# The input projection in pairs of 16-bit floats, with each weight block's power-of-two scale found on the chip

**Profile.** How to read it: one execution, slowest core, us unless ns; L and a number is a source line. 1 busy time by engine, 2 the same in 40 slices (tenths; PEclk the granted TensorE clock), 3 DMA queues, 4 the chain that set the end, 5 groups by cost and what they waited for, 6 DMA issues and landing times.

```text
span 1975.0 us, 32721 instructions
## 1 busy us (share of the span) xinstructions
PE 1839.5 (93%) x11988; PEld 1525.0 (77%) x11988; DVE 1106.6 (56%) x2236; ACT 761.0 (39%) x1333; POOL 109.4 (6%) x183
## 2 busy tenths in 40 slices
PE   5979999999999999998699999999999999999987
PEld 3868888888887878787599986679666976696676
DVE  4535554544465565656654458763677357646742
ACT  3534555545554545454422234431223113312321
POOL 3110101001010101010000000000000000000011
PEclk9989999999999999998799999999999999999999
DMA  6140512323231404033243221111111111111121
GB/s 219 31 127 23 155 44 79 119 56 132 58 99 35 121 11 133 21 112 135 78 133 111 80 63 33 53 40 45 43 53 35 51 44 53 34 53 43 46 70 63
DMA packets 153967, 144.82 MB, mean 73 GB/s; under 512 B 8008, under 2 KB 134066, under 8 KB 153888
## 3 DMA queue, kind: packets, MB, share of 16 engines
q1 hardware_dynamic: 135296, 78.29, 14.3%
q0 software_dynamic: 18592, 65.46, 9.4%
HBM read 112.61 MB, written 31.11 MB: 73 GB/s over the span
## 4 chain that ended last, share of the span: by engine, by line
PE 78%; DVE 8%; issue 6%; ACT 5%; DMA 3%; POOL 0%; DVEq 0%; ACTq 0%; SPq 0%; POOLq 0%
PE bank L717 45%; PE psS L717 17%; PE psO L717 10%; PE psT L905 2%; DMA gate<-gate_scr 2%; ACT pT_h L1084 1%; PE bank L777 1%; DVE m_a L1782 1%; DVE m_b L1782 1%; ACT sc L1269 0%; PE psT L901 0%; DVE o_l L1477 0%; PE psT L717 0%; PE psT L746 0%; DMA x_tm<-in_x_prompt 0%
## 5 line engine op out<-in xcount | busy, mean ns | idle before, releaser
L717 PE MATMUL bank<-xn_hi,w_h 128*128 128x364 f32 (+1 forms) x952 | 326.8, 343 | 18.5 <-DVE xn_lo L1477 11.7
L717 PE MATMUL bank<-xn_lo,w_h 128*128 128x364 f32 (+1 forms) x952 | 315.5, 331 | 0.0
L717 PE MATMUL bank<-xn_hi,w_l 128*128 128x364 f32 (+1 forms) x952 | 315.2, 331 | 0.0
L717 PEld LDWEIGHTS bank<-xn_hi,w_h 128*128 128x128 f32 x952 | 181.6, 191 | 32.1 <-issue 22.5
L717 PEld LDWEIGHTS bank<-xn_lo,w_h 128*128 128x128 f32 x952 | 181.8, 191 | 0.0
L717 PEld LDWEIGHTS bank<-xn_hi,w_l 128*128 128x128 f32 x952 | 181.4, 190 | 0.0
L717 PE MATMUL psS<-x_h,wf_l 128*128 128x364 f16 (+1 forms) x528 | 167.5, 317 | 0.0
L717 PE MATMUL psS<-x_h,wf_h 128*128 128x364 f16 (+1 forms) x528 | 167.5, 317 | 0.0
L717 PE MATMUL psS<-x_l,wf_h 128*128 128x364 f16 (+1 forms) x528 | 167.5, 317 | 0.0
L1400 ACT ACTIVATE ct<-u,vecs 128x1090 f32<-128x1090 f32 x44 | 57.1, 1297 | 271.1 <-DVE u L1900 236.9
L1084 ACT ACTIVATE w_h<-wraw 128x1024 fp32r<-128x1024 f32 x89 | 93.5, 1052 | 158.2 <-PE psO L717 158.2
(11 more groups left out here) (356 smaller groups left out, 4115.8 us busy)
## 6 DMA issues: line engine op xcount, KB each, us to landing
wraw<-in_w_up SPq DMA_DIRECT2D x44, 512.0 KB, 3.8
wraw<-in_w_in SPq DMA_DIRECT2D x41, 512.0 KB, 3.7
gate<-gate_scr POOLq DMA_DIRECT2D x16, 544.0 KB, 4.5
wraw<-in_w_down SPq DMA_DIRECT2D x16, 384.0 KB, 3.3
wraw<-in_w_down SPq DMA_DIRECT2D x16, 320.0 KB, 3.1
x_scr<-xT POOLq DMA_DIRECT2D x8, 544.0 KB, 4.9
cum_s<-c_scr POOLq DMA_DIRECT2D x8, 544.0 KB, 7.5
sqq<-rt_scr SPq DMA_DIRECT2D x16, 272.0 KB, 4.1
```

What stands on the lines that cost most here:

```text
L717: return pe.matmul(out, w, x, start=first, stop=last, **kw)
```

**Timings so far.**

- time, median of 3 (lowest to highest): 1978.8 us (1975.8 to 1979.28)
- profiled execution: time, span: 1976.58 us, 1975.0 us
- TensorE matmul busy: 1839.5 us (93%)
- VectorE busy: 1106.6 us (56%)
- ScalarE busy: 761.0 us (39%)
- mean granted TensorE clock: 0.973 of full
- unit from 470 to 580 us: TensorE, VectorE, ScalarE busy of 110 us: 106.92, 57.57, 58.05 us
- stretch from 690 to 800 us: the same, and the clock: 103.07, 63.49, 58.52 us, 0.97
- short vector instruction on one column (128x1, f_scl), mean: 154 ns

**Computes.**

```python
h = rms_norm(x, g_attn)                   # x: 1024 prompt rows and 64 sample rows, 1024 wide
z = h @ w_in                              # 1024 x 5128: q, k, v and forget of A; q, k, v of B; two gates
logf = log_sigmoid(z_forget + b_f)
qa, ka, qb, kb = rms_norm of each 64-wide head of z
oA = softmax(qa ka / 8 + cumsum(logf) differences) va            # 8 heads of 64, causal
oB = (softmax(qb1 kb1) - lam * softmax(qb2 kb2)) vb              # 4 heads, 128-wide values
x1 = x + (sigmoid(z_gA) * (oA @ w_oa) + sigmoid(z_gB) * (rms_norm(oB) @ w_ob)) @ w_out
y  = x1 + (silu(a) * b) @ w_down,  [a|b] = conv3(rms_norm(x1) @ w_up)
```

**Change tried.** The activations xn and the weights are kept as 16-bit floats (F16) in place of F32R. So that they fit that type, each weight block is scaled by a power of two. Its peak is reduced on VectorE from `wraw` (WA), spread over the partitions by a matmul with ones (WP), and turned into scale and inverse by short instructions on VectorE (WS); then the high half is made with the scale. The inverses go into the copies out of PSUM. The gain vector gets a scale in the same way, once. The high half of G1 is made after job G02 and not after G01, and that of FIRST after G11 and not after KT2.

```diff
-PROLOGUE_PLAN = ["F0", "F1", "F2", ("W", "K"), "Q0", "Q1", "Q2", ("FORGET",), ("W", "V"), "K0", "K1", "K2",
+PROLOGUE_PLAN = ["F0", "F1", "F2", ("W", "K"), "Q0", "Q1", "Q2", ("FORGET",), ("WA", "V"), "K0", "K1", "K2",
+                 ("WP", "V"), ("WS", "V"), ("W", "V"),
                  "SQ0", "SQ1", "SQ2", "SK0", "SK1", "SK2", "KC0", "KC1", "V0", "V1", ("NORM",), "V2", ("VA",), "VT0", "VT1",
-                 "VT2", "VS0", ("VB",), ("SCALE",), "KT0", "KT1", "KT2", ("SPLIT", 0, 1),
-                 ("WFIRST",), ("SPLIT", 2)]
+                 "VT2", "VS0", ("VB",), ("SCALE",), ("WA", "FIRST"), "KT0", ("WP", "FIRST"), "KT1", "KT2", ("SPLIT", 0, 1),
+                 ("WS", "FIRST"), ("WFIRST",), ("SPLIT", 2)]
 PROLOGUE_JOBS = [x for x in PROLOGUE_PLAN if isinstance(x, str)]
-PROLOGUE_BLOCKS = {"F": (1, 1), "Q": (2, 0), "K": (3, 1), "V": (4, 0)}
+PROLOGUE_BLOCKS = {"F": (1, 1), "Q": (2, 0), "K": (3, 1), "V": (4, 0), "FIRST": (5, 0)}
 
 def unit_plan(kind, nxt):
     if nxt:
-        slots = {"first": ["Q0"], "second": ["Q1"], "third": ["Q2"], (0, 0): ["V0"], (0, 1): ["SQ0"], (1, 0): ["V1"],
-                 (1, 1): ["CS0", "SQ1"], (2, 0): ["V2"], (2, 1): ["SQ2"], (3, 0): ["K0"], (3, 1): ["K1", "SK0"],
-                 (4, 0): ["K2", "SK1"], (4, 1): ["SK2", "VT0"], (5, 0): ["VT1", "VT2"], (5, 1): ["G00"], (6, 0): ["VS0"],
-                 (6, 1): ["G01"], (7, 0): ["G02"], (7, 1): ["KC0"], (8, 0): ["G10", "KC1", "KT0", "KT1", "KT2"], (8, 1): ["G11"],
+        slots = {"first": [("WA", "V"), "Q0"], "second": ["Q1", ("WP", "V"), ("WS", "V")], "third": ["Q2"],
+                 (0, 0): ["V0"], (0, 1): ["SQ0", ("WA", "K")], (1, 0): ["V1", ("WP", "K"), ("WS", "K")],
+                 (1, 1): ["CS0", "SQ1"], (2, 0): ["V2"], (2, 1): ["SQ2", ("WA", "G0")],
+                 (3, 0): ["K0", ("WP", "G0"), ("WS", "G0")], (3, 1): ["K1", "SK0"], (4, 0): ["K2", "SK1"],
+                 (4, 1): ["SK2", "VT0"], (5, 0): ["VT1", "VT2"], (5, 1): ["G00"], (6, 0): ["VS0"],
+                 (6, 1): [("WA", "G1"), "G01"], (7, 0): ["G02", ("WP", "G1"), ("WS", "G1")], (7, 1): ["KC0"],
+                 (8, 0): ["G10", "KC1", "KT0", "KT1", "KT2", ("WA", "FIRST")],
+                 (8, 1): ["G11", ("WP", "FIRST"), ("WS", "FIRST")],
                  "end": [ "G12", "OT0", "OT1", "OT2"]}
     else:
-        slots = {"first": ["G00"], "second": ["G01"], "third": ["G02"], (0, 0): ["G10"], (1, 0): ["G11"], (1, 1): ["CS0"],
+        slots = {"first": [("WA", "G1"), "G00"], "second": ["G01", ("WP", "G1"), ("WS", "G1")], "third": ["G02"], (0, 0): ["G10"], (1, 0): ["G11"], (1, 1): ["CS0"],
                  (2, 0): ["G12"], "end": ["OT0", "OT1", "OT2"]}
...
-    then = {"CS0": [("VC",)], **({"KT2": [("H", "FIRST")], "VT2": [("ROOT",)]} if nxt else {})}
-    later = {"VS0": [("VB",)], **({"V2": [("VA",)], "VT2": [("RD",)], "G02": [("SCALE",)], "KT2": [("L", "FIRST")]} if nxt else {})}
+    then = {"CS0": [("VC",)], **({"G11": [("H", "FIRST")], "VT2": [("ROOT",)]} if nxt else {})}
+    later = {"VS0": [("VB",)], **({"V2": [("VA",)], "VT2": [("RD",)], "G02": [("SCALE",)], "G11": [("L", "FIRST")]} if nxt else {})}
...
-WEIGHTS_AFTER = {True: {"Q0": "V", "V1": "K", "K2": "G0", "G01": "G1"}, False: {"G00": "G1"}}
+WEIGHTS_AFTER = {True: {"Q0": "V", "V1": "K", "K2": "G0", "G02": "G1"}, False: {"G00": "G1"}}
...
-    xn = [sb_n("xn_hi", [P, KB, T], F32R), sb_n("xn_lo", [P, KB, T], F32R)]
+    xn = [sb_n("xn_hi", [P, KB, T], F16), sb_n("xn_lo", [P, KB, T], F16)]
     wraw = sb_n("wraw", [P, KB, P])
-    wsp = [[sb_n(f"w_{'hl'[h]}{s}", [P, KB, P], F32R) for h in range(2)] for s in range(2)]
+    wsp = [[sb_n(f"w_{'hl'[h]}{s}", [P, KB, P], F16) for h in range(2)] for s in range(2)]
...
+        def spread_weights(out, number):
+
+            pe.wait_ge(S["wa_d"], number)
+            mm(out, ones_b[:], peak_b[:, 3:4], True, True).then_inc(S["wp_f"], 1)
+
...
+                if it[0] in ("AV", "WP") and spread:
+                    pe.wait_ge(S["ws_d"], U.block(spread) * 4 - 3)
+                    spread = None
...
+                elif it[0] == "WP":
+                    if last_av is None:
+                        pe.wait_ge(S["spl_d"], u * 3 + 3)
+                    else:
+                        pe.wait_ge(S["o_d"], last_av)
+                    spread_weights(psO[:, 300:301], U.block(it[1]))
+                    spread = it[1]
...
+            act.wait_ge(S["ws_d"], number * 4 - 1)
+            copy(wsp[slot][0][:], wraw[:], scale=w_scale).then_inc(S["wh_d"], 1)
...
-            elif k == 7:
-                w_high(0, 2)
         act.wait_ge(S["vecT"], 1)
         copy(vecs[:, 0:280], psO[:, 0:280]).then_inc(S["vecD"], 1)
+        w_high(0, 2)
...
-                r = act.activation(gate_st[g][:, tok], src, ACT.Tanh, scale=0.5)
+                if c == 0 and g == 0 and not U.nxt:
+                    act.wait_ge(S["gh2_d"], 1)
+                r = act.activation(gate_st[g][:, tok], src, ACT.Tanh, scale=(w_inv if U.nxt else last_inv)[kind])
...
         def w_low(slot, number):
             dve.wait_ge(S["wh_d"], number)
-            rest(wsp[slot][1][:], wraw[:], wsp[slot][0][:]).then_inc(S["wl_d"], 1)
+            scaled_rest(wsp[slot][1][:], wraw[:], w_scale, wsp[slot][0][:]).then_inc(S["wl_d"], 1)
+
+        def w_peak(number):
+
+            dve.wait_ge(S["wraw_s"], number * 16)
+            dve.tensor_reduce(out=peak_b[:, 3:4], in_=wraw[:].rearrange("p k c -> p (k c)"), axis=AX, op=ALU.max,
+                              apply_absolute_value=True).then_inc(S["wa_d"], 1)
+
+        def power_of(top, scale, inverse, found, steps, before, headroom):
+
+            dve.tensor_scalar(top, found, 2.0 ** -100, None, ALU.max).then_inc(S[steps], 1)
+            dve.wait_ge(S[steps], before + 1)
+            dve.tensor_scalar(top.bitcast(I32), top.bitcast(I32), EXPONENT, None, ALU.bitwise_and).then_inc(S[steps], 1)
+            dve.wait_ge(S[steps], before + 2)
+            dve.tensor_scalar(inverse.bitcast(I32), top.bitcast(I32), float(-headroom * ONE_EXP), None, ALU.add)
+            dve.tensor_scalar(scale.bitcast(I32), top.bitcast(I32), -1.0, float((254 + headroom) * ONE_EXP),
+                              ALU.mult, ALU.add).then_inc(S[steps], 1)
+            dve.wait_ge(S[steps], before + 3)
+
+        def w_power(number, found, inverse, half=False):
+
+            dve.wait_ge(S["wp_f"], number)
+            power_of(w_top, w_scale, inverse, found, "ws_d", number * 4 - 4, 14)
+            dve.tensor_scalar(inverse, inverse, g_half if half else g_inv, None, ALU.mult).then_inc(S["ws_d"], 1)
 
         for k in range(KB):
             dve.wait_ge(S["xT_e"], 3 * k + 3)
             wait(dve, "ms_f", k - 1)
             dve.tensor_tensor(sq1[k % 2][:], xT[:, k, :], xT[:, k, :], ALU.mult).then_inc(S["sq_d"], 1)
-            if k == 4:
+            if k == 1:
+                w_peak(1)
+            elif k == 2:
+                dve.wait_ge(S["wp_f"], 1)
+                power_of(w_top, w_scale, w_inv["F"], banks[0][:, 0:1], "ws_d", 0, 14)
+                dve.tensor_copy(w_top, w_inv["F"]).then_inc(S["ws_d"], 1)
+            elif k == 4:
                 w_low(1, 1)
+            elif k == 6:
+                w_peak(2)
+        dve.wait_ge(S["wp_f"], 2)
+        power_of(w_top, w_scale, w_inv["Q"], banks[1][:, 0:1], "ws_d", 4, 14)
+        dve.tensor_copy(w_top, w_inv["Q"]).then_inc(S["ws_d"], 1)
+        dve.wait_ge(S["vecD"], 1)
+        dve.tensor_reduce(out=peak_b[:, 2:3], in_=gain_attn, axis=AX, op=ALU.max,
+                          apply_absolute_value=True).then_inc(S["gp_d"], 1)
+        dve.wait_ge(S["gp_f"], 1)
+        power_of(g_top, g_scale, g_inv, banks[0][:, 0:1], "gs_d", 0, 9)
+        dve.tensor_scalar(gain_in, gain_attn, g_scale, None, ALU.mult).then_inc(S["gs_d"], 1)
+        for n in ("F", "Q"):
+            dve.tensor_scalar(w_inv[n], w_inv[n], g_inv, None, ALU.mult)
+        dve.tensor_scalar(g_half, g_inv, 0.5, None, ALU.mult).then_inc(S["gs_d"], 1)
         w_low(0, 2)
...
+            if k == 4:
+                w_peak(3)
+            elif k == 6:
+                w_power(3, psT[:, 0:1], w_inv["K"])
...
+                elif it[0] == "WA":
+                    w_peak(U.block(it[1]))
+                elif it[0] == "WS":
+                    w_power(U.block(it[1]), psO[:, 300:301], w_inv[it[1]], it[1] in ("G0", "G1"))
```

More of the change, by code:

```diff
@@ L90, in jobs @@
         for n in slots.get(slot, []):
+            if isinstance(n, tuple):
+                plan.append(n)
+                continue
             plan.append(("J", n))
@@ L267, in build @@
     x_peaks = sb("x_peaks", [P, 3 * KB])
+    w_scl = sb("w_scl", [P, 24])
+    w_top, w_scale = w_scl[:, 0:1], w_scl[:, 1:2]
+    w_inv = {n: w_scl[:, 2 + i:3 + i] for i, n in enumerate(("Q", "V", "K", "G0", "G1", "F"))}
+    w_inv["FIRST"] = w_inv["Q"]
+    last_inv = {"G0": w_scl[:, 20:21], "G1": w_inv["G1"]}
+    g_top, g_scale, g_inv, g_half = (w_scl[:, 8 + i:9 + i] for i in range(4))
+    gain_in = w_scl[:, 12:20]
```

(57 more changed lines are left out.)

**After the run.** Slower: a run takes 1.8% more time than it did.

The changed kernel takes 2008.26 us (2007.01 to 2015.66) against 1977.3 us for the kernel before on the same chips: the ratio is 1.0176, 95% interval 1.0155 to 1.0197. It is about 31 to 35 us slower, and lies above the predicted range.

A forecast was written before the change was run, and what follows sets the result against it. TensorE was taken to bound the kernel where the change acts. The terms, 1979 - 40 + 27 + 5 + 6 + 5 + 4, gave 1986 us, put at 1984 because some waits would overlap; range 1964 to 2000 us.

The forecast's parts named there:

- 16-bit matmuls give back 40 us: In the projection jobs of 24 matmuls, 16-bit operands save 0.36 us per job over 123 jobs: 44 us, taken as 40.
- The scale of gate block G1 is found behind job G02: Ahead of job G10, TensorE idles 3.8 us in each of seven units for scale, normalizations and low half: 27 us.
- 5 us for a lower granted clock after these gaps: After the idle gaps of TensorE ahead of G10, a lower granted clock adds 5 us.
- Prologue 5 us: At the program's start, one high half ahead of the square roots and two more peaks in VectorE's chain lose some 5 us.
- End of a unit 6 us: The low half of the next unit's first block now stands ahead of the output normalization: 6 us over the units.
- Short waits of the attention on the scales 4 us: In the attention units, short waits on the scales add 4 us.

**Why the prediction was wrong.**

The prediction was right in direction: slower, by a chain behind job G02, the last job of the first gate block. It said 1984 us with a top of 2000; measured was 2008.26 us, ratio 1.0176. Below, "16-bit matmuls alone" is the kernel before with the types changed and no scales. The prediction's steps:

- **16-bit matmuls give back 40 us.** Right. With the types changed and no scales the kernel took 1931.88 us, a ratio of 0.9804, 39 to 41 us below the kernel before (44.6 us between the two profiled executions).
- **The scale of gate block G1 is found behind job G02, and the chain of scale, normalizations and low half leaves TensorE idle 3.8 us ahead of job G10 in each of seven units, 27 us.** Right. The time from the start of G02 to that of G10 grew from 36.3 us with 16-bit matmuls alone to 62.9 us, 26.6 us over seven units (3.6 us in four of them, 4.1 in three).
- **5 us for a lower granted clock after these gaps.** Too low by 9 us. The job behind the gap took 6.06 us instead of 3.71 in the unit looked at, at a granted clock of 0.50, and the interval from G10 to G11 grew by 14.1 us over seven units, in every one of them. The chain at G1 thus cost 41 us. This chain is the main cause of the slowdown: with the scale of G1 found one job earlier, and all the added work of VectorE left in, both intervals went back (from 124.9 to 84.7 us together) and the kernel took 1976.18 us, a ratio of 1.0021. That is 31 us less, nearly the whole slowdown. A page of the Trainium skill, "TensorE: Matmul & The Clock Gate" (section "HAM oscillation — how this bites in real kernels"), describes a wait that lets the clock fall, so that the work after it starts at the low rate. The trace agrees: 0.50 after the gap, in the job behind it.
- **Prologue 5 us.** Too low by 12.6 us, the step that failed most: the first unit's job Q0 started at 145.4 us and not at 130.1, 15.3 us later and 17.6 later than with 16-bit matmuls alone. The prediction put one high half and two peaks into the sum. It missed that the first peak stands in the loop that squares the activations and waits 3.82 us for a load, that TensorE waits 4.3 us with the next transposes until that peak is there, and that the gain's chain waits for a matmul. The reciprocal of the norms started 11.3 us later. With constants for these scales, and the high half of block Q back inside the loop, it started 10.0 us earlier again and the first unit 8.2 us earlier; that kernel took 2000.21 us. The cause of the rest of the prologue's loss, some 9 us against the 16-bit matmuls alone, stays open: no run takes a part of it away.
- **End of a unit 6 us, for the low half of the next unit's first block ahead of the output normalization.** The size is about right, in part by luck: from the start of G11 to the next unit's Q0 there are 7.1 us more than with 16-bit matmuls alone, but 3.8 of them lie between G11 and G12, where TensorE makes the matmul that spreads that block's peak and then waits for VectorE to read it (0.30 us in the fourth unit). Only 3.3 lie behind G12, where the low half stands. With G1 early, G12 to Q0 took 6.7 to 6.9 us in the first four units; with this block's scale and halves also made earlier it took 6.3 to 6.4, close to the 6.2 to 6.4 of the 16-bit matmuls alone.
- **Short waits of the attention on the scales 4 us.** Too low, and it missed what was in them. From a unit's job Q0 to its job V0 the kernel took 7.4 us more than with 16-bit matmuls alone. The load of block V now starts 3.7 to 4.0 us before the unit's first job in the second to the fifth unit and not about 8 us, since it waits for the low half of the unit's first block (begun at 586.76 us, with Q0 at 592.03; before 556.09 and 565.42). There it travels with the unit's other loads, took 14.5 us in the fourth unit, and in the first four units VectorE waited 3.15 to 5.50 us for it ahead of the scores. With V loaded early into its own buffer, on top of the earlier G1, the kernel took 1965.61 us instead of 1976.18, and Q0 to V0 was back at 110.0 us from 121.2. But 3.2 of the 7.4 us lie in the sixth and seventh unit, where nothing waits for that load: there TensorE waits 1.91 us for the output normalization and the granted clock is down behind it (0.87 and 0.56 in the two windows of 3 us around the sixth unit's Q0). With G1 early the wait there is the same 1.91 us, the clock stays at 1.00, and the stretch takes 15.06 us and not 16.42.

The sum of the differences to the 16-bit matmuls alone, from the two traces: 17.6 at the start, 26.6 and 14.1 at G1, 7.4 at V, 7.1 at the unit's end, 2.0 between V0 and G02 (416.3 + 30.0 less 414.3 + 30.0) and 2.5 behind the seven units is 77.3 us, as the spans differ (2007.7 and 1930.4). The prediction had 47 us for the same, and took 2 off for waits that would overlap. Its three misses, the clock, the prologue and the short waits, have one sign: a wait was priced by its own length, and not with what follows from it.

**What to carry to other kernels.**

A faster type is paid for where its preparation stands in the order, more than by the instructions that it adds: 31 us of this loss came back by moving one block's scale one job ahead, with no work taken away. When a scale has to be found from loaded data, look for the place where the data have landed and the engine that finds it has slack, since an engine in strict order that waits for a load also holds back all that stands behind it. And price an idle gap of TensorE with the slower job after it: here 26.6 us of gaps brought 14.1 us more.

**What the runs showed of the hardware.**

- After a wait of 3.39 us (four units) or 3.82 us (three) the next job ran slow, 5.5 to 6.8 us instead of 3.7, in seven of seven units. With the low half ahead of the normalization the wait was 1.31 to 1.33 us in four units and 2.35 in three, and the next job was slow in one of the four and in two of the three. The same length of wait thus came out either way. So did the wait of 1.91 us at the end of a unit: at the start of the sixth and the seventh unit the clock fell behind it in the changed kernel, and stayed at 1.00 with G1 scaled one job earlier.
- The 512 KB load of a weight block takes 3.9 us in the median and took 14.5 us beside loads that together moved 390 GB/s. Another page of the Trainium skill, "DMA: Bandwidth & Descriptors" (section "Queues, rings and completion order"), says that each DMA engine serves the queues it has work for in turns; the long load beside the other traffic agrees with that, and no run here tests it.
- The spacing of 24 matmuls of 360 columns is 152.5 ns in 16 bits (3.66 us) and 167.5 ns in the 32-bit form (4.02 us), and the weight load in front of each fell from a mean of 191 to 100 ns.
